# A routing chain re-cut, and one context projection moved from beside it into the expert branch behind the first gate products

### Which function is being tuned?

```python
def hier_moe(v, w_grp, b_grp, w_exp, b_exp, w_gate, w_up, w_down):     # v: 256 x 1024
    grp_prob = softmax(vt @ w_grp + b_grp)                             # 4 groups
    p_grp, g_sel = lax.top_k(grp_prob, 1)
    exp_logits = (vt @ w_exp + b_exp).reshape(-1, 4, 8)
    in_grp = exp_logits of the group g_sel                             # 8 experts
    p_in, e_sel = lax.top_k(softmax(in_grp), 2)
    w = p_grp * p_in / sum(p_in)
    expert_id = g_sel * 8 + e_sel
    combine = w, scattered to the token's two experts of 32
    for e in range(32):
        hdn = silu(vt @ w_gate[e]) * (vt @ w_up[e])                    # w_gate, w_up: 1024 x 512
        y = y + (combine[:, e:e + 1] * hdn) @ w_down[e]                # w_down: 512 x 1024

def ab_project(u, in_w, ...):              # also called with uc, the normed context
    p = u @ in_w
    qa, ka, va, za, cq, ckv, kr, zb = split(p)      # cq and kr: the 416 columns "cq" of the kernel
```

### What does the change do?

The wait for the group softmax's exponentials and their sum move behind the one-hot matrix; two pairs of chained operations are issued as two and two; counts, keys and flag are put in another order, and the first eight experts' `places` are made ahead of the branch. The cq quarters are no longer run beside the routing: all four are run in the branch, in the sparse one after the four G tiles of group 0 and before its U tiles. The cq tiles are still loaded where they were.

```diff
+        def pe_put_off(e, name, cols, U=Uc):
+            for c in range(4):
+                w = W[f"ctx/{name}.{c}"]
+                e.wait_ge(w.full, w.n)
+                for i, t in enumerate(bank["ctx/" + name]):
+                    if c == 0:
+                        free(e, t)
+                    for k in range(2):
+                        ins = e.matmul(t.ps[:, 0:cols], U[:, 2 * c + k, i * 128:(i + 1) * 128], w.v[:, k, 0:cols], start=c + k == 0, stop=c + k == 4)
+                    if c == 3:
+                        ins.then_inc(t.full, 1)
+                if c < 3:
+                    used_up(f"ctx/{name}.{c}", ins)
+                else:
+                    W.release(f"ctx/{name}.{c}", t.full, t.n)
...
         def pe_context_a(e):
             all_emptied(e, "cnorm")
-            yield from pe_plain_lin(e, "cq", 416)
+            for c in range(4):
+                W[f"ctx/cq.{c}"]
+            for _ in range(2):
+                bank.take(FOUR, "ctx/cq")
+            yield
...
         def pe_route(e, steps):
+            MOE.at = 1
...
-            some(steps, 3)
+            some(steps, 1)
             t = bank.take(MOE, "count")
...
-            some(steps, 1)
...
             e.tensor_tensor(eg, g4, m1.to_broadcast([128, 2, 4]), ALU.subtract).then_inc(grp_top, 1)
-            e.wait_ge(grp_exp, 1)
-            chain(e.tensor_reduce(sg[:, :, 0], eg, X, ALU.add))
             first_max(oh4, g4, m1, 4)
             groups = tb_.rearrange("p i (g e) -> p i g e", g=4)
             for i in range(2):
-                chain(e.tensor_tensor(groups[:, i], e32[:, i], bc(oh4[:, i], 2, 8), ALU.mult))
-                chain(e.tensor_reduce(in8[:, i], groups[:, i].rearrange("p g e -> p e g"), X, ALU.add))
+                V_.did(e.tensor_tensor(groups[:, i], e32[:, i], bc(oh4[:, i], 2, 8), ALU.mult))
+            V_.after()
+            for i in range(2):
+                V_.did(e.tensor_reduce(in8[:, i], groups[:, i].rearrange("p g e -> p e g"), X, ALU.add))
+            V_.after()
...
             e.tensor_tensor(av[:, 1], bc(t8[:, 1], 1, 4), bc(oh4[:, 1], 2, 8), ALU.mult).then_inc(routing, 1)
+            e.wait_ge(grp_exp, 1)
+            V_.did(e.tensor_reduce(sg[:, :, 0], eg, X, ALU.add))
             e.wait_ge(e2_exp, 1)
...
             e.wait_ge(routing, ONEHOT)
+            V_.did(e.tensor_reduce(cnt[:, :], t.ps[:, 64:96], X, ALU.max))
             e.scalar_tensor_tensor(out=key[:, :, :], in0=t.ps[:, 0:64].rearrange("p (i e) -> p i e", i=2), scalar=1.0, in1=A,
-                                   op0=ALU.add, op1=ALU.mult).then_inc(routing, 1)
-            e.tensor_reduce(cnt[:, :], t.ps[:, 64:96], X, ALU.max).then_inc(t.evac, 1)
+                                   op0=ALU.add, op1=ALU.mult).then_inc(t.evac, 1)
+            V_.after()
+            e.tensor_copy(flag[:, :], cnt[0:1, :]).then_inc(routing, 1)
             e.wait_ge(t.evac, t.n)
-            e.tensor_copy(flag[:, :], cnt[0:1, :]).then_inc(routing, 1)
+            dve_places(e, 0)
             some(steps, 4)
+
+        def dve_places(e, x):
+            for i in range(2):
+                ins = e.tensor_tensor(places_[:, i, x:x + 8, :], bc(C("iota")[:, 0:CAP], 1, 8), bc(key[:, i, x:x + 8], 2, CAP), ALU.is_equal)
+            ins.then_inc(placed, 1)
...
                 up(p, "g")
+                if p == 0:
+                    pe_put_off(e, "cq", 416)
                 if p > 0:
                     put_back(p - 1)
                 up(p, "u")
...
-            e.wait_ge(routing, KEYED)
-            for x in range(0, 32, 8):
-                for i in range(2):
-                    ins = e.tensor_tensor(places_[:, i, x:x + 8, :], bc(C("iota")[:, 0:CAP], 1, 8), bc(key[:, i, x:x + 8], 2, CAP), ALU.is_equal)
-                ins.then_inc(placed, 1)
             gathered(0)
+            for x in range(8, 32, 8):
+                dve_places(e, x)
...
         def pe_dense(e, steps):
+            pe_put_off(e, "cq", 416)
```

More of the change, by code:

```diff
@@ L2469, in build @@
         routing, summed, moe_done = (sem(n) for n in ("routing", "summed", "moe_done"))
-        ONEHOT, COMBINED, KEYED, FLAGGED = 1, 2, 3, 4
+        ONEHOT, COMBINED, FLAGGED = 1, 2, 3
+        placed = sem("placed")
         def turned_rows(i):
@@ L2569, in dve_route @@
             e.wait_ge(routing, ONEHOT)
+            V_.did(e.tensor_reduce(cnt[:, :], t.ps[:, 64:96], X, ALU.max))
             e.scalar_tensor_tensor(out=key[:, :, :], in0=t.ps[:, 0:64].rearrange("p (i e) -> p i e", i=2), scalar=1.0, in1=A,
-                                   op0=ALU.add, op1=ALU.mult).then_inc(routing, 1)
-            e.tensor_reduce(cnt[:, :], t.ps[:, 64:96], X, ALU.max).then_inc(t.evac, 1)
+                                   op0=ALU.add, op1=ALU.mult).then_inc(t.evac, 1)
+            V_.after()
+            e.tensor_copy(flag[:, :], cnt[0:1, :]).then_inc(routing, 1)
             e.wait_ge(t.evac, t.n)
-            e.tensor_copy(flag[:, :], cnt[0:1, :]).then_inc(routing, 1)
+            dve_places(e, 0)
             some(steps, 4)
+        def dve_places(e, x):
+            for i in range(2):
+                ins = e.tensor_tensor(places_[:, i, x:x + 8, :], bc(C("iota")[:, 0:CAP], 1, 8), bc(key[:, i, x:x + 8], 2, CAP), ALU.is_equal)
+            ins.then_inc(placed, 1)
         sbank = Banks(ps, [None] * 4 + [sem(f"moe_full{i}") for i in range(4)], [None] * 4 + [sem(f"moe_evac{i}") for i in range(4)])
         up_used, down_used = sem("up_used"), sem("down_used")
-        placed, weighed = sem("placed"), sem("weighed")
+        weighed = sem("weighed")
         CTX_WORK, CTX_POINTS, CTX_FROM, CTX_LAST, CTX_NORM2 = 1901, 94, 8, 81, 1552
```

### What did one profiled run look like?

One profiled execution on the slowest core, in us unless ns is written; L12 is line 12 of the kernel. 1 busy time (PEld: TensorE's weight loads), 2 busy tenths in 40 slices (PEclk: granted clock), 3 DMA queues, 4 the chain that ended last, 5 costly groups with the idle time before them and its releaser, 6 DMA issues. The chain is left out here.

```text
span 1166.1 us, 17358 instructions
## 1 busy us (share of the span) xinstructions
PE 1076.1 (92%) x6836; PEld 702.3 (60%) x6836; DVE 474.1 (41%) x1046; ACT 412.9 (35%) x790; POOL 194.6 (17%) x272
## 2 busy tenths in 40 slices
PE   9999888989998888888989899999999999999997
PEld 7887555557532324344544235357876986989775
DVE  4567446435201002123332021106875645454655
ACT  5455444343120002024241002014445653445873
POOL 2002652000000000003120000004522233001651
PEclk9999999999999999999999899999999999999999
DMA  9847696736899999999999999996511424665300
GB/s 366 316 165 289 233 344 237 304 152 264 345 427 430 430 429 428 430 430 429 429 431 424 428 427 428 429 373 229 165 64 43 163 62 135 201 187 189 104 11 36
DMA packets 55575, 332.51 MB, mean 285 GB/s; under 512 B 5824, under 2 KB 6080, under 8 KB 42944
## 3 DMA queue, kind: packets, MB, share of 16 engines
q1 hardware_dynamic: 55488, 331.34, 72.1%
HBM read 330.27 MB, written 1.05 MB: 284 GB/s over the span
## 5 line engine op out<-in xcount | busy, mean ns | idle before, releaser
L508 ACT ACTIVATE ab<-w 128x1024 fp32r<-128x1024 f32 (+2 forms) x115 | 119.8, 1048 | 178.2 <-PE ps L524 169.3
L518 DVE TENSOR_TENSOR ab<-w,ab 128x1024 fp32r<-128x1024 f32 (+2 forms) x99 | 122.9, 1247 | 125.5 <-ACT ab L508 125.2
L2618 PE MATMUL ps<-w,vT 128*32 128x512 f32 x1008 | 122.7, 611 | 32.3 <-DMA w<-in_w_gate 24.1
L524 PE MATMUL ps<-ab,uA 128*128 128x512 f32 x320 | 100.3, 395 | 3.1 <-DVE ab L518 1.3
L524 PE MATMUL ps<-UA,ab 128*128 128x256 f32 x512 | 94.4, 285 | 1.3 <-DVE ab L518 1.3
L2618 PEld LDWEIGHTS ps<-w,vT 128*32 128x32 f32 x1008 | 28.3, 110 | 110.4 <-issue 71.4
L524 PE MATMUL ps<-ab,UA 128*128 128x512 f32 (+1 forms) x288 | 87.9, 386 | 0.0
L524 PEld LDWEIGHTS ps<-UA,ab 128*128 128x128 f32 x512 | 80.3, 192 | 2.0 <-DVE ab L518 1.5
L524 PE MATMUL ps<-UB,ab 128*128 128x256 f32 x256 | 72.4, 283 | 0.0
L524 PEld LDWEIGHTS ps<-ab,uA 128*128 128x128 f32 x320 | 59.1, 188 | 17.6 <-issue 2.1
L2668 PE MATMUL ps<-w,bSPT 128*32 128x512 f32 x512 | 60.5, 597 | 8.4 <-ACT bSPT L2726 5.5
(11 more groups left out here) (548 smaller groups left out, 1855.8 us busy)
## 6 DMA issues: line engine op xcount, KB each, us to landing
w<-in_w_gate SPq DMA_DIRECT2D x32, 2048.0 KB, 16.5
w<-in_w_down SPq DMA_DIRECT2D x32, 2048.0 KB, 17.5
w<-in_w_up SPq DMA_DIRECT2D x31, 2048.0 KB, 18.0
w<-in_w_ada SPq DMA_DIRECT2D x48, 512.0 KB, 6.6
w<-in_w_c SPq DMA_DIRECT2D x42, 512.0 KB, 4.4
w<-in_w_m SPq DMA_DIRECT2D x16, 512.0 KB, 4.7
w<-in_ab_out_w SPq DMA_DIRECT2D x10, 512.0 KB, 6.7
w<-in_w_out SPq DMA_DIRECT2D x8, 512.0 KB, 12.3
```

The lines of the kernel that those rows point to most:

```text
L508: e.activation(sp.a(j), w.v, ACT.Copy).then_inc(sp.whole, 1)
L518: e.tensor_tensor(sp.b(j), w.v, sp.a(j).bitcast(F32), ALU.subtract).then_inc(sp.parts[j % NAB], 1)
L524: ins = e.matmul(out_, l[x], r[y], start=start and n == 0, stop=stop and n == 2)
L2618: ins = e.matmul(t.ps[o, :], ve[:, p % 2, 2 * c + k, o], rows_at(w.v, 2 * a + k), start=c + k == 0, stop=c + k == 4)
```

### How fast was the old version?

| | before |
|---|---|
| median of 3 runs | 1172.0 us (1170.11 to 1173.13) |
| profiled execution, its time | 1167.95 us |
| profiled execution, its span | 1166.1 us |
| TensorE busy, share of the span | 1076.1 us, 92% |
| VectorE busy | 474.1 us, 41% |
| ScalarE busy | 412.9 us, 35% |
| DMA traffic of the slices from 321 to 758 us | 421 to 431 GB/s |
| idle of TensorE before the gate and up products, ended by a load of w_gate | 24.1 us |

### Faster or slower?

The kernel needs nearly the same time, 0.35% more.

The changed kernel takes 1175.23 us (median of 20 runs, 1170.19 to 1177.65), the kernel before 1170.48 us in the runs beside it (20 runs, 1165.15 to 1175.45). The ratio is 1.0035 with a 95% interval of 1.0023 to 1.0048: slower, by 2.7 to 5.6 us.

A forecast was written before the change was run, and what follows sets the result against it. The prediction took the stream of expert weights to bound the kernel from 304 to about 758 us. A 7.5 us hole less a 2 us earlier start made it 5.5 us slower: 1177 us, between 1172.5 and 1181.

The forecast's parts named there:

- the hole ahead of the first down load: Weight stream, 297 to 304 us: some 4.7 us empty, all eight places full while the first down load waits for a gate tile.
- the closure of the stream behind it: Expert weight loads, 304 to about 758 us: near 430 GB/s without a gap before; what counts is whether that stays so.
- The hole of 7.5 us: Stream before group 1's first load: asked for 30.8 us behind the first D load, against about 23 us of traffic; 7.5 us dry.
- The start about 2 us earlier: End of routing: gather some 3 us earlier at full clock, less if slower; first D load near 300 us instead of 302.0.
- One reason: Routing: the combine weights on VectorE hold back the keys, set against the shorter chain; no size of its own given.
- The other: Routing: TensorE, idle for about 5 us before the count, may come back slower, making the gather's gain less than 3 us.
- the clock was a smaller matter than the hole: Routing: a slower TensorE only trims the gather's 3 us gain, said as 2 us, against a stream 7.5 us dry.
- TensorE's lag hides in its waits: Experts, behind the moved quarters: TensorE's own lag adds nothing to the sum; no separate size given.
- The sum of 5.5 us: Whole kernel: 7.5 us of dry stream less 2 us of earlier start, 5.5 us slower.

### Why was the prediction right, and where its terms were off?

The main cause of the loss: 11.4 us of context products between the first gate products and the first up products put back the first down product, the place of its weights came free 11.5 us later, and the stream of expert weights stood empty for 6.8 us near 328 us. The experts ended 7.7 us later behind the first down load than before, against a start that was only 2.0 us earlier. With these products almost all left out and the routing unchanged, the kernel took 0.9981 of before's time (0.9966 to 0.9996) instead of 1.0035 (1.0023 to 1.0048).

- That only the hole ahead of the first down load and the closure of the stream behind it count: right. Over the rest of the experts the loads run at 428 GB/s in both kernels, so nothing is caught up. The Trainium skill, "DMA: Bandwidth & Descriptors", section "Bandwidth", lists 425 GB/s for a 16 MB load; the 428 GB/s of these traces agree, and leave no faster rate to catch up with.
- The hole of 7.5 us: right. The prediction asked when 10 MB would be through and when the next place would come free. In the traces the first load of group 1 is asked for 30.52 us behind the first down load (30.8 forecast, 19.01 before), and 7.7 us of that reach the end of the experts. The stream could spare 3.9 us, good to about 1 us, as delays of that place by 5.9, 11.5 and 24.1 us showed alike; the prediction's own numbers had implied 4.3.
- The start about 2 us earlier: right in size, in part by luck. The down load was asked for 1.98 us sooner behind the first gate load. Counted from that load the gather began 4.1 us earlier, where the prediction had 3, and 0.95 us of it had no place in the sum: the router's products began 7.75 us behind that load instead of 8.70, as in all six traces that have the edit `MOE.at = 1`, the only one ahead of them, which starts the transposes before them in another PSUM bank; TensorE's wait of 0.87 us for VectorE there is gone. One reason was wrong: the keys didn't wait for the combine weights on VectorE but for the count, which took 2.31 us instead of 1.20. The other was right: after an idle stretch of 5.2 us TensorE worked at a granted clock of 0.50 (1.2 instead of 2.4 GHz) until near 297 us, so the gather took 5.88 us instead of 3.73. But the clock had fallen near 283 us, ahead of that idle stretch, so idling is not shown to be why it fell.
- That the clock was a smaller matter than the hole: borne out. Products that nobody reads, put into the idle stretch, brought the gather back to 3.73 us and the down load another 1.6 us forward, yet the kernel stayed at 1.0025 (1.0008 to 1.0042) of before, with the hole as long as ever.
- That TensorE's lag hides in its waits: not seen against. The release that came 11.5 us later left 7.7 us at the experts' end, near the 6.8 us for which the stream stood empty.
- The sum of 5.5 us: the traces' 7.7 - 2.0 = 5.7 us at the experts' end agrees. The whole ratio gives 4.1 us (2.7 to 5.6), so the forecast lies at the upper end of what was measured. The two profiled executions differ by 7.8 us; 1.8 us of that lie behind the experts, where one group of 32 products took 8.78 us after and 7.15 us before. In the slow case the granted clock was 0.50 for about 3 us there, in the quick one 1.00 throughout. That fall came in six of the eight traces: also with the routing of before and 24 us of late work, and with only the chain changed (8.83 us), but not with two quarters on either side (7.15 us). So it doesn't go with the moved products; what decides it stays open.

The recut chain by itself, with the quarters where they were, measured 0.9992 (0.9975 to 1.0010) of before's time: TensorE's quarters, not VectorE's chain, then set the count. Its first quarter ran mostly at the halved clock and took 4.73 us instead of 3.04, so what the chain brings at full clock isn't shown.

### What carries over to other kernels?

When a stream of loads is the bound and each load waits for a buffer, ask of any work that you move which buffer's release comes behind it: add the work's length to that release and set it against the bytes still on the way. Here some 4 us were free and every microsecond above that was lost for good, although TensorE had waits to hide it in later. Work that fills an engine's wait beside a serial chain may be in the best place it can have; taking it out shortened the way to the first load by 2 us of the 4.1 that the gather's start gained, since the granted clock stood at 0.50 through the idle stretch and most of the gather.

### What did the runs show of the hardware that wasn't expected?

- The granted clock can fall though TensorE is shown busy. In six of the eight traces it went to 0.50 between 280 and 284 us, during or right behind the router's 32 products of 36 columns; in the two others (the kernel before, and the same routing with late work added) it stayed at 1.00 through the same products. These two are the ones without the recut routing, and in them the products began 0.95 us later behind the first gate load; whether that decides it or chance does, no run shows. Where other products followed at once, it was back at 1.00 some 3 to 7 us later; where TensorE then idled for about 5 us, it stayed at 0.50 until 296 to 298 us (the changed kernel, and the same with cq left out). The Trainium skill, "TensorE: Matmul & The Clock Gate", section "Part 1: The HAM clock gate (the "warmup" mystery)", says that activity lifts a halved clock and that the moment of the change varies from run to run; the traces agree on both: in all six the clock rose while products ran, and in the two with the same routing it did so 24.9 and 25.4 us behind the first gate load.
- A float32 product of 256 columns is two instructions of 0.218 us in the trace (55 products, 110 instructions, 24.01 us). Counting products as instructions doubled two doses.
